# A kernel of eight transformer layers: the sparse and the block mixer take their projections between the heads

### What does this kernel compute?

```python
# nsa: 8 query heads in 2 key groups, three attention branches per head
q, kc, vc, ks, vs, kw, vw, gates = jnp.split(h @ w_in, ...)          # 1024 x 2584
q = _apply_rope(_rms_norm(q, q_gain), cos, sin)
kc, ks, kw = [_apply_rope(_rms_norm(k, k_gain[i]), cos, sin) for i, k in enumerate((kc, ks, kw))]
kc = jnp.einsum('bnlgd,lde->bnge', kc[:, cidx] + cmp_pos[0], w_cmp[0])   # 15 compressed rows per group
vc = jnp.einsum('bnlgd,lde->bnge', vc[:, cidx] + cmp_pos[1], w_cmp[1])
o = g[:, :, 0] * o_c + g[:, :, 1] * o_s + g[:, :, 2] * o_w           # compressed, selected, window
return out @ w_out                                                  # 1024 x 1024
# moba: 8 heads, one causal attention each (256 positions are one block)
q, k, v = jnp.split(h @ w_in, 3, axis=-1)                            # 1024 x 3072
q = _apply_rope(_rms_norm(q, q_gain), cos, sin); k = _apply_rope(_rms_norm(k, k_gain), cos, sin)
p = softmax(q k^T * scale, causal); return (p v) @ w_out             # 1024 x 1024
```

### What was edited?

`nsa` and `moba` go through `fused` too. In `moba` a chunk holds two heads' queries and the same heads' keys; two chunks come first, and the other four and most of the output projection's first six row blocks are dealt out among the 12 steps of the heads. In `nsa` five chunks come first, then the compression, and the last chunk (queries of heads 4 to 7) and the same part of the output projection are dealt out among the 28 steps of the 24 head branches. The compression takes the weights as the moving side for keys as well as values, 128 columns each, for both groups in one product. In `nsa` the keys are scaled and transposed once, the queries once per head and no longer once per branch. The inverse root of a query's norm is no longer multiplied into the query; it is the row scalar of the scores on DVE. ACT takes the raw heads out of PSUM, squares them and scales the keys alone. The rotation is four DVE operations on up to 512 columns, in place of six on up to 1024.

```diff
+            "nsa": [[(D, HALF)], [(0, HALF)], [(D + 2 * KVW, KVW), (D + 4 * KVW, KVW)], [(D + 5 * KVW, KVW + 3 * H2)],
+                    [(D + 3 * KVW, KVW)], [(HALF, HALF)]],
+            "moba": [[(0, GRP), (D, GRP)], [(GRP, GRP), (D + GRP, GRP)], [(2 * GRP, GRP), (D + 2 * GRP, GRP)],
+                     [(2 * D, HALF)], [(3 * GRP, GRP), (D + 3 * GRP, GRP)], [(2 * D + HALF, HALF)]],
...
+            "nsa": [("in", 2, BOTH, -1, -1), ("in", 3, BOTH, -1, -1), ("in", 4, BOTH, -1, -1), ("in", 5, BOTH, 0, 8),
+                    ("out", 0, BOTH, 11, 13), ("out", 1, BOTH, 14, 16), ("out", 2, BOTH, 17, 19),
+                    ("out", 3, BOTH, 20, 22), ("out", 4, LOWER, 24, 24), ("out", 5, LOWER, 26, 26)],
+            "moba": [("in", 2, LOWER, 0, 0), ("in", 2, UPPER, 0, 1), ("in", 3, LOWER, 1, 1), ("in", 3, UPPER, 2, 2),
+                     ("in", 4, LOWER, 2, 3), ("in", 4, UPPER, 3, 4), ("in", 5, LOWER, 4, 5), ("in", 5, UPPER, 5, 6),
+                     ("out", 0, BOTH, 7, 7), ("out", 1, BOTH, 8, 8), ("out", 2, BOTH, 9, 9),
+                     ("out", 3, BOTH, 10, 10), ("out", 4, LOWER, 11, 11), ("out", 5, LOWER, 11, 11)],
...
-                             mask="causal", y=h * DH2, scale=SCALE2) for h in range(H2)]
+                hs = [dict(q=h * DH2, k=("proj", D + h * DH2), v=("proj", 2 * D + h * DH2), dh=DH2,
+                           mask="causal", y=h * DH2) for h in range(H2)]
+                for h in range(H2):
+                    at = [NORMED[kind].index(((0, 1, 2, 4)[h // 2], t)) for t in range(TT)]
+                    hs[h]["rs"] = [4 * b + h % 2 for b in at]
+                    if h % 2 == 0:
+                        hs[h]["keyed"], hs[h]["scaled"] = True, at[-1] + 1
+                for h, chunks_ in ((0, 4), (4, 6)):
+                    hs[h]["v_taken"] = chunks_
...
+                    g, at = h // HPG, len(hs)
+                    blocks = [NORMED[kind].index(((1, 5)[g], t)) for t in range(TT)]
+                    common = dict(q=h * DH2, dh=DH2, y=h * DH2, slot=h % 2, rs=[4 * b + h % HPG for b in blocks])
+                    for br in (1, 2):
+                        hs.append(dict(common, k=("keys", (br - 1) * KVG + g), mask="causal",
+                                       v=("proj", D + (2 * br + 1) * KVW + g * DH2), gate=br * H2 + h, first=br == 1))
+                    hs.append(dict(common, k=("cmp", g), v=("cmp", g), mask="cmp", gate=h, first=False))
+                    hs[at]["turn"] = True
+                    if h % HPG == 0:
+                        hs[at]["roped"] = hs[at]["scaled"] = blocks[-1] + 1
...
+                    keys = keys_t[:, h["k"][1] // KVG, h["k"][1] % KVG, 0:w] if h["k"][0] == "keys" \
+                        else qk[0:kd, b, TT * P:TT * P + w]
...
+                def compressed():
+
+                    at = KVG * N_CMP
+                    for s_, dst in ((0, S), (1, O)):
+                        for u in range(4):
+                            m = n + chunk_unit(kind, 4) + CHUNK_UNITS + 4 * s_ + u
+                            pe.wait_ge(unit_full[m % RING], 2 * LOADED * (m // RING + 1))
+                            for h in range(2):
+                                for j in range(4):
+                                    l = 8 * u + 4 * h + j
+                                    last = mm(dst[0:at, 0, 0:DH2], cmp_in[:, s_, l, :, :].rearrange("p g n -> p (g n)"),
+                                              ring[:, m % RING, h, j * P:(j + 1) * P], start=(l == 0), stop=(l == CMP_L - 1))
+                            last.then_inc(unit_used, 1)
...
+                def nsa_lead():
+
+                    dense([cell for cell in lead if cell[1] == 2])
+                    keyed()
+                    for s_ in range(2):
+                        transposes([proj[:, t, D + s_ * KVW + g_ * DH2:D + s_ * KVW + (g_ + 1) * DH2]
+                                    for g_ in range(KVG) for t in range(TT)], c["T"])
+                        c.up("T")
+                    dense([cell for cell in lead if cell[1] > 2])
+                    prepared()
+                    if base:
+                        pe.wait_ge(s_taken, base)
+                        pe.wait_ge(o_taken, base)
+                    compressed()
+                    keyed()
+                    for s_ in (2, 4):
+                        transposes([proj[:, t, D + s_ * KVW + g_ * DH2:D + s_ * KVW + (g_ + 1) * DH2]
+                                    for g_ in range(KVG) for t in range(TT)], c["T"])
+                        c.up("T")
...
+                if kind == "nsa":
+                    nsa_lead()
+                else:
+                    dense(lead)
...
+                        if "keyed" in h:
+                            keyed()
+                        if "roped" in h:
+                            pe.wait_ge(head_ready, roped + h["roped"])
                         if "sums" in h:
                             copied(sums_at[0])
-                        turned_qk.append(turn_qk(h))
+                        turned_qk.append(turn_qk(h) if turns(h) else turned_qk[-1])
...
-                def turn_kv():
-
-                    prepared()
-                    for s in range(2):
-                        transposes([proj[:, t, D + s * kvw + g * DH2:D + s * kvw + (g + 1) * DH2]
-                                    for g in range(KVG) for t in range(TT)], c["T"])
-                        c.up("T")
-                linear(ACT_PAIR, NSA_IN, after={2: turn_kv})
-                prepared()
-                proj_complete()
-                n = c["unit"]
-                for s in range(2):
-                    for u in range(4):
-                        m = n + 4 * s + u
-                        pe.wait_ge(unit_full[m % RING], 2 * LOADED * (m // RING + 1))
-                        for h in range(2):
-                            for j in range(4):
-                                l = 8 * u + 4 * h + j
-                                w = ring[:, m % RING, h, j * P:(j + 1) * P]
-                                if s == 0:
-                                    last = mm(S[:, 0, 0:KVG * N_CMP], w,
-                                              cmp_in[:, 0, l, :, :].rearrange("p g n -> p (g n)"),
-                                              start=(l == 0), stop=(l == CMP_L - 1))
-                                else:
-                                    for g in range(KVG):
-                                        last = mm(G[0:N_CMP, g, 0, 0:DH2], cmp_in[:, 1, l, g, :], w,
-                                                  start=(l == 0), stop=(l == CMP_L - 1))
-                        last.then_inc(unit_used, 1)
-                c["unit"] = n + 8
-                prepared()
-                attention(plan("nsa"))
...
+                def squares(d, t):
+                    if t == 0:
+                        act.wait_ge(first_done, ch + d + 1)
+                    else:
+                        act.wait_ge(unit_used, n + chunk_unit(kind, d) + CHUNK_UNITS)
                     if last_square:
                         act.wait_ge(*last_square)
-                    for h in range(nh):
-                        at = c0 + h * DH2
-                        ins = fn(nrm[:, t, h * DH2:(h + 1) * DH2], proj[:, t, at:at + DH2], ACT.Square,
-                                 accum_out=head_sum[:, b // TT, t * H2 + h:t * H2 + h + 1])
+                    at, w = 4 * blocks.index((d, t)), widths_of(kind)[d]
+                    src = G[:, t, d % 2, 0:w]
+                    raw = rows_in(kind, d, t)
+                    if len(raw.shape) == 3:
+                        src = src.rearrange("p (b n) -> p b n", b=2)
+                    fn(raw, src, ACT.Copy).then_inc(raw_ready, 1)
+                    act.wait_ge(raw_ready, c.up("raw"))
+                    for h in range(normed_heads(kind, d)):
+                        one = raw[:, h // 2, h % 2 * DH2:(h % 2 + 1) * DH2] if len(raw.shape) == 3                             else raw[:, h * DH2:(h + 1) * DH2]
+                        ins = fn(square_tmp[:, h * DH2:(h + 1) * DH2], one, ACT.Square,
+                                 accum_out=head_sum[:, at + h:at + h + 1])
                     ins.then_inc(sq_ready, 1)
                     last_square[:] = [sq_ready, c.up("sq_ready")]
...
+                def keys(d, where):
+
+                    for t in range(TT):
+                        b = blocks.index((d, t))
+                        act.wait_ge(small_ready, scaled + b + 1)
+                        act.wait_ge(head_ready, roped + b + 1)
+                        for h, col in where:
+                            blk = proj[:, t, col:col + DH2]
+                            ins = fn(blk, blk, ACT.Copy, scale=head_rs[:, 4 * b + h:4 * b + h + 1])
+                    ins.then_inc(keys_ready, 1)
+                return squares, keys
...
+                if "scaled" in h:
+                    dve.wait_ge(small_ready, c["small"] + h["scaled"])
```

(165 more changed lines are left out.)

274 lines of the change are left out of this document (125 added, 149 removed).

### Where does the old version spend its time?

The page is one execution under the profiler, slowest core; times in us unless marked ns, Lnnn a source line. Parts: engine busy times, 40 slices in busy tenths (PEclk is TensorE's granted clock), DMA queues, the critical chain, the costliest instruction groups (busy, mean ns, idle before and its releaser), DMA issues.

```text
span 3527.9 us, 52143 instructions
## 1 busy us (share of the span) xinstructions
PE 3322.5 (94%) x19516; PEld 2885.2 (82%) x19516; DVE 1992.6 (56%) x2832; ACT 1643.8 (47%) x2477; POOL 205.9 (6%) x239
## 2 busy tenths in 40 slices
PE   6998999998999998999998999799969998999899
PEld 5976988976988977988977978688758877887697
DVE  5555556565556555656555655655545555556563
ACT  4444444444444445444444543544444455445553
POOL 1011001000001000001011011000000000101100
PEclk9998999998999999999998998899989999999899
DMA  6653655542556643555552655055515540555254
GB/s 202 191 182 96 192 177 186 185 150 83 186 180 190 192 142 108 174 190 185 190 182 90 198 171 165 5 167 186 179 43 170 191 162 11 169 191 179 72 192 154
DMA packets 399915, 551.98 MB, mean 156 GB/s; under 512 B 34960, under 2 KB 235744, under 8 KB 399744
## 3 DMA queue, kind: packets, MB, share of 16 engines
q1 hardware_dynamic: 395936, 536.10, 47.1%
q0 software_dynamic: 2976, 10.81, 0.9%
q10 hardware_dynamic: 832, 2.74, 0.2%
HBM read 548.47 MB, written 1.05 MB: 156 GB/s over the span
## 4 chain that ended last, share of the span: by engine, by line
PE 83%; DVE 10%; ACT 3%; issue 1%; DMA 1%; POOL 0%; SPq 0%; DVEq 0%; ACTq 0%; POOLq 0%
PE G L724 15%; PE G L720 15%; PE G L721 15%; PE G L821 10%; PE G L823 10%; PE G L822 10%; DVE ring_lo_sb L1705 3%; PE T L696 3%; PE G L1190 1%; PE O L944 1%; DVE act_hi_sb L1719 1%; PE S L915 1%; DVE act_lo_sb L1729 1%; ACT ring_hi_sb L1261 1%; ACT work_sb L1402 0%
## 5 line engine op out<-in xcount | busy, mean ns | idle before, releaser
L1705 DVE TENSOR_TENSOR ring_lo_sb<-ring_sb,ring_hi_sb 128x1024 fp32r<-128x1024 f32 (+2 forms) x996 | 1203.5, 1224 | 664.7 <-ACT ring_hi_sb L1261 646.5
L1261 ACT ACTIVATE ring_hi_sb<-ring_sb 128x1024 fp32r<-128x1024 f32 (+1 forms) x1028 | 1062.0, 1045 | 835.5 <-DMA ring_sb<-ffn_w_down 223.4
L821 PE MATMUL G<-act_hi_sb,ring_hi_sb 128*128 128x256 f32 x3072 | 857.2, 279 | 0.0
L823 PE MATMUL G<-act_hi_sb,ring_lo_sb 128*128 128x256 f32 x3072 | 854.8, 278 | 0.0
L822 PE MATMUL G<-act_lo_sb,ring_hi_sb 128*128 128x256 f32 x3072 | 854.6, 278 | 0.0
L720 PE MATMUL G<-ring_hi_sb,hid_hi_sb 128*128 128x512 f32 x1456 | 584.0, 401 | 14.5 <-DVE hid_lo_sb L1738 8.1
L721 PE MATMUL G<-ring_lo_sb,hid_hi_sb 128*128 128x512 f32 x1456 | 581.7, 400 | 0.0
L823 PEld LDWEIGHTS G<-act_hi_sb,ring_lo_sb 128*128 128x128 f32 x3072 | 577.2, 188 | 0.0
L821 PEld LDWEIGHTS G<-act_hi_sb,ring_hi_sb 128*128 128x128 f32 x3072 | 577.0, 188 | 0.0
L822 PEld LDWEIGHTS G<-act_lo_sb,ring_hi_sb 128*128 128x128 f32 x3072 | 576.8, 188 | 0.0
L724 PE MATMUL G<-ring_hi_sb,hid_lo_sb 128*128 128x512 f32 x1408 | 560.3, 398 | 0.0
(11 more groups left out here) (230 smaller groups left out, 2569.1 us busy)
## 6 DMA issues: line engine op xcount, KB each, us to landing
ring_sb<-ffn_w_gate_up SPq DMA_DIRECT2D x704, 256.0 KB, 3.9
ring_sb<-ffn_w_down SPq DMA_DIRECT2D x352, 256.0 KB, 3.7
ring_sb<-mlp_w_up SPq DMA_DIRECT2D x256, 256.0 KB, 3.7
ring_sb<-mlp_w_down SPq DMA_DIRECT2D x256, 256.0 KB, 3.6
ring_sb<-a_w_in SPq DMA_DIRECT2D x48, 256.0 KB, 4.2
ring_sb<-sb_w_in SPq DMA_DIRECT2D x48, 256.0 KB, 3.9
ring_sb<-moba_w_in SPq DMA_DIRECT2D x48, 256.0 KB, 4.0
ring_sb<-nsa_w_in SPq DMA_DIRECT2D x40, 256.0 KB, 4.0
```

The source lines that it names most:

```text
L821: mm(dst, hi, act_hi[:, kt, :], start=(kt == 0 and f == 0), stop=False, skip_group_check=True)
L823: last = mm(dst, lo, act_hi[:, kt, :], start=False, stop=(kt == KT - 1), skip_group_check=True)
L1261: fn(ring_hi[:, s_, :, 0:w], ring[:, s_, :, 0:w], ACT.Copy).then_inc(hi_ready, 1)
L1705: v.tensor_tensor(ring_lo[:, s_, :, 0:w], ring[:, s_, :, 0:w], ring_hi[:, s_, :, 0:w], ALU.subtract).then_inc(lo_ready, 1)
```

### How fast was the old version?

| | |
|---|---|
| median of 3 runs | 3537.99 us (3530.67 to 3545.78) |
| profiled execution, span | 3529.59 us, 3527.9 us |
| mean granted TensorE clock | 0.968 |
| PE busy | 3322.5 us (94%) |
| DVE busy | 1992.6 us (56%) |
| ACT busy | 1643.8 us (47%) |
| POOL busy | 205.9 us (6%) |
| chain that ended last | PE 83%, DVE 10%, ACT 3% |
| HBM | 156 GB/s over the span |

### What was predicted before the run?

TensorE was taken to bound the kernel nearly everywhere, less so in the two changed mixers, whose heads leave it idle. Savings of 24 + 14 + 4 = 42 us gave 3496 us, range 3474 to 3521 us.

### Did it help?

The edit saved 1.4% of the run time.

The changed kernel took 3486.63 us (median of 4 runs, 3479.61 to 3493.55) against 3537.62 us before (4 runs): a ratio of 0.986, 95% interval 0.9831 to 0.9889, or 51 us less. The profiled execution took 3479.61 us.

A forecast was written before the change was run, and what follows sets the result against it.

The forecast's parts named there:

- First term: In both changed mixers' heads, dealt dense products close two thirds of PE's 36.4 us of idle, 24 us less.
- Second term: Sparse mixer's compression, 13.83 + 15.68 us before: both halves in the second's form take 15.7 us, 13.8 us less.
- Third term: In the two changed mixers, fewer transpositions and a clock that falls less give perhaps 4 us more.
- Norms and rotation: In the changed mixers, this work changes place more than size; no gain was put on it.
- The way to the other side: Dealt portions wait behind rounding and softmax; 28 + 12 head steps grow 2 us each, 80 us against 42: about 3575 us.

### Why was the prediction right in its total and off in its terms?

- **Outcome.** 3496 us was forecast, with a range of 3474 to 3521 us and a chance of 0.86 for faster; 3486.63 us was measured, against 3537.62 us before. The gain was forecast as 42 us and came to 51 us.
- **Main cause.** Dealing the projections' dense products among the heads' steps is worth the most. With both mixers otherwise unchanged but nothing dealt, and the output behind the heads in the same order, the sparse stage took 197.7 us in place of 180.1 and the block stage 135.5 in place of 126.6. That is 26.5 us of the 47.4 us that the change took from the two stages; the kernel's ratio to before was 0.9934 in place of 0.986.
- **First term: dealt products close two thirds of the heads' PE idle, 24 us.** Measured: 26.5 us, 17.6 in the sparse mixer and 8.9 in the block mixer; 2.8 of the 17.6 lie ahead of the compression, where both kernels run the same code. The size held, but partly by luck, for closed idle is the smaller part of it. With dealing, PE's idle in the two stages was 10.5 us less (39.5 in place of 50.0) and its busy time for the same products 16.0 us less, with the granted clock over the heads at 0.90 and 0.97 in place of 0.79 and 0.82. Against the kernel before, idle fell by only 6.4 us (from 45.9) and busy time by 41.0 us. In the sparse heads the idle stayed about the same, 22.7 us before and 20.8 us after, because the heads themselves became lighter for PE: without dealing they idle 27.9 us of 87.2. On the path, dealing there gives what leaves it (27.1 us of chunk and output) less what the heads grow by (12.2 us).
- **Second term: the compression in one form for both halves, 13.8 us.** In the two traces it fell from 29.5 to 14.1 us. Put back alone in its old forms it cost 11.3 us of the stage, in one execution. The step holds for the values: half as many products, an estimated 7 us. It fails for the keys: their 13.83 us were read as the price of the form, but the granted clock was 0.50 in that row. At 1.00 the old and the new form both take 0.11 us a product. What the new form gives there is the clock: with the old forms put back it fell from 1.00 to 0.50 while the products with 30 moving columns ran, and the compression took 26.0 us at a mean of 0.80; with the new forms it took 14.1 us at 1.00.
- **Third term: fewer transpositions and a clock that falls less, "perhaps 4 us".** This is the term that was mis-sized most. Of the 56 transpositions that went, the queries' 32 were put back alone, with their 16 copies on ACT: the sparse stage took 8.0 us more, in one execution. The clock comes on top, inside the two terms above.
- **Norms and rotation were said to change place more than size.** Over the two stages DVE was busy 204.6 us before and 199.5 after, ACT 173.4 and 164.7. No run put them back, so what their new place gave is not shown.
- **Not counted at all.** Before, the sparse mixer's last chunk had 24 columns, and its 48 products took 6.6 us: 0.11 us each, and 0.21 us for the last 13, at a granted clock of 0.50. Now these columns ride in a chunk of 280, beside one of 256 in place of one of 512. By the spacings of the rows (0.13 and 0.11 us, against 0.23 and the 6.6 us) that is an estimated 6 us saved; no run took it alone. With it the parts come to 26.5 + 11.3 + 8.0 + 6 = 52 us, 4 to 5 us above what the stages lost: taken back one by one, they overlap, and each is read from one profiled execution.
- **The way to the other side** was 2 us of growth in each of 40 steps, from rounding that stands in line with a softmax. The loop is there: with nothing dealt in the block mixer and the rounding of both engines in the same step, a step of the chain took 4.6 us and the heads 47.3 us, against 37.4 us with ACT one unit ahead. But in the changed kernel the sparse heads grew by 12.2 us over 28 steps, 0.44 us a step, for 27.1 us taken in.

### What carries over to other kernels?

A stretch whose idle on the bounding engine stays the same may still have been filled: ask what the idle would be without the filling, and count what left the open path less what the stretch grew by. Here, where three engines share a latency-bound chain, 14.8 of the 27.1 us dealt into the sparse heads came for free. Compare busy time for the same products as well as idle: in the two stages 16.0 of dealing's 26.5 us were busy time, with a higher granted clock, and only 10.5 were idle. Before a row is taken as the price of a form, look at its granted clock: 64 products of the old compression took 13.83 us at 0.50, and would have taken an estimated 7 us at 1.00, by the 0.11 us of one there. Price small PE work in the chain, such as a repeated transposition, at what it takes on PE and on the engine that copies it out: 3.5 and 5.9 us here, of which 8.0 us reached the stage. An edit that takes dealing back also changes when a ring's buffers come free: look behind the stage's end before the whole difference is put down to the edit.

### What did the runs show that was not expected?

At a granted clock of 1.00, a product of 24 columns cost as much here as one of 256. In the kernel before, products of the 24-column chunk start 0.11 us apart there; in the kernel after, those of the 256-column chunk do too. From the timeline of PE before:

```profile
2166.78 0.26 PE L720 MATMUL G<-ring_hi_sb,act_hi_sb 128*128 128x24 f32 x1
2166.89 0.26 PE L721 MATMUL G<-ring_lo_sb,act_hi_sb 128*128 128x24 f32 x1
```

and after:

```profile
2146.06 0.28 PE L768 MATMUL G<-ring_hi_sb,act_hi_sb 128*128 128x256 f32 x1
2146.17 0.28 PE L769 MATMUL G<-ring_lo_sb,act_hi_sb 128*128 128x256 f32 x1
```

Both have a stationary side of 128 columns. The Trainium skill, page "TensorE: Matmul & The Clock Gate", section "LDWEIGHTS (loading the stationary operand)", puts a load at its columns divided by 1.2, in ns, which is 107 ns for 128 columns; the trace agrees in the spacing, 0.11 us from one load to the next at a granted clock of 1.00, while the record of one load lasts 0.19 us. At 0.50 these loads start 0.21 us apart. That the load sets the price is not shown: the compression's products start 0.11 us apart too, and their stationary side has 30 columns.

The granted clock was low over heads in which PE had gaps: 0.79 over the undealt sparse heads, 0.90 with the portions dealt in; 0.77 over the block heads before, 0.97 in the dealt ones. It also fell where PE ran without a gap, on narrow moving sides. In the kernel before it went from 1.00 to 0.50 within the 24-column chunk and stayed there for the 64 compression products of 30 columns. With the old compression put back into the changed kernel it fell to 0.50 among those same products. With the new forms, 128 columns moving, it was 1.00 over the compression. The level shows in the rows of 512 columns, 0.43 us a product at 1.2 GHz behind the sparse heads, 0.23 to 0.24 us where the clock is 2.4 GHz.
